# Memory attention: the low parts of the next head's second query tile between later additions, and another bank pair for one output part of the last head

**Profiler page.** How to read it: one execution, slowest core, us unless ns; L and a number is a source line. 1 busy time by engine, 2 the same in 40 slices (tenths; PEclk the granted TensorE clock), 3 DMA queues, 4 the chain that set the end, 5 groups by cost and what they waited for, 6 DMA issues and landing times.

```text
span 2942.1 us, 44372 instructions
## 1 busy us (share of the span) xinstructions
PE 2859.0 (97%) x18009; PEld 2787.4 (95%) x18009; DVE 1562.9 (53%) x1868; ACT 771.9 (26%) x1261; POOL 765.7 (26%) x350
## 2 busy tenths in 40 slices
PE   8999999999999999999999999999999999999996
PEld 8986799998999999999999999999899999999996
DVE  8867455555555444544463343555564555455444
ACT  5217644233311111111141111432341111111112
POOL 0106325222421211212251211521252211212213
PEclk9989999999999999999999999999999999999998
DMA  8274331110111111111111111121011111111111
GB/s 314 108 158 149 135 99 59 57 43 29 44 50 43 43 50 43 44 49 43 50 42 45 44 50 43 58 65 44 29 44 43 43 50 43 45 48 43 50 43 67
DMA packets 69132, 187.33 MB, mean 64 GB/s; under 512 B 7328, under 2 KB 25120, under 8 KB 67760
## 3 DMA queue, kind: packets, MB, share of 16 engines
q1 hardware_dynamic: 48928, 156.84, 15.8%
q10 hardware_dynamic: 20112, 29.19, 3.5%
HBM read 167.44 MB, written 21.59 MB: 64 GB/s over the span
## 4 chain that ended last, share of the span: by engine, by line
PE 84%; DVE 6%; POOL 4%; issue 3%; ACT 2%; DMA 1%; DVEq 0%; POOLq 0%; ACTq 0%; SPq 0%
PE PS L982 26%; PE PS L984 26%; PE PS L983 26%; POOL RSTD L1585 3%; PE PS L1126 2%; DVE G L859 1%; DVE X L889 1%; PE PS L1183 1%; PE PS L1146 0%; PE PS L1174 0%; PE PS L1326 0%; POOL WL L1576 0%; DVE HL L756 0%; DVE XQL L744 0%; DVE XQL L750 0%
## 5 line engine op out<-in xcount | busy, mean ns | idle before, releaser
L982 PE MATMUL PS<-XH,WH 128*128 128x352 f32 x3456 | 1119.8, 324 | 9.9 <-POOL WL L1576 4.3
L984 PE MATMUL PS<-XH,WL 128*128 128x352 f32 x3456 | 1112.0, 322 | 0.0
L983 PE MATMUL PS<-XL,WH 128*128 128x352 f32 x3456 | 1109.6, 321 | 0.0
L1576 POOL TENSOR_TENSOR WL<-WR,WH 128x1024 fp32r<-128x1024 f32 x216 | 527.0, 2441 | 1969.0 <-ACT WH L1673 1969.0
L982 PEld LDWEIGHTS PS<-XH,WH 128*128 128x128 f32 x3456 | 649.1, 188 | 16.7 <-POOL WL L1576 7.1
L983 PEld LDWEIGHTS PS<-XL,WH 128*128 128x128 f32 x3456 | 650.5, 188 | 0.8
L984 PEld LDWEIGHTS PS<-XH,WL 128*128 128x128 f32 x3456 | 651.1, 188 | 0.0
L1673 ACT ACTIVATE WH<-WR 128x1024 fp32r<-128x1024 f32 x216 | 228.6, 1060 | 1359.8 <-PE PS L984 1332.4
L982 PE MATMUL PS<-HH,WH 128*128 128x352 f32 x1662 | 540.3, 325 | 6.6 <-DVE X L806 3.3
L984 PE MATMUL PS<-HH,WL 128*128 128x352 f32 x1662 | 534.4, 322 | 0.0
L983 PE MATMUL PS<-HL,WH 128*128 128x352 f32 x1662 | 533.4, 321 | 0.0
(11 more groups left out here) (327 smaller groups left out, 2780.7 us busy)
## 6 DMA issues: line engine op xcount, KB each, us to landing
WR<-in_w SPq DMA_DIRECT2D x224, 512.0 KB, 3.2
WK<-in_w SPq DMA_DIRECT2D x16, 512.0 KB, 4.8
XR<-in_x ACTq DMA_DIRECT2D x8, 528.0 KB, 7.3
X<-in_x SPq DMA_DIRECT2D x8, 528.0 KB, 7.5
out_y<-X SPq DMA_DIRECT2D x8, 528.0 KB, 3.0
WX<-in_w SPq DMA_DIRECT2D x8, 512.0 KB, 5.7
CM<-scratch_cm SPq DMA_DIRECT2D x2, 2048.0 KB, 10.3
scratch_uj<-UJ ACTq DMA_DIRECT2D x1, 2128.0 KB, 7.0
```

The lines of the kernel that those rows point to most:

```text
L982: pe.matmul(out, h, rh, start=start, stop=False)
L983: pe.matmul(out, h, rl, start=False, stop=False)
L984: return pe.matmul(out, l, rh, start=False, stop=stop)
L1576: pool.tensor_tensor(WL[:, s, :], WR[:, s, :], WH[:, s, :].bitcast(F32), ALU.subtract).then_inc(w_lo, 1)
```

**Old kernel.**

- time, median of 3 (lowest, highest): 2943.57 us (2942.31, 2948.49)
- profiled execution: its own time, its span: 2943.91 us, 2942.1 us
- TensorE busy: 2859.0 us, 97%
- VectorE busy: 1562.9 us, 53%
- ScalarE busy: 771.9 us, 26%
- GpSimd busy: 765.7 us, 26%
- chain that ended last: PE 84%, DVE 6%, POOL 4%, issue 3%, ACT 2%, DMA 1%
- mean granted TensorE clock: 0.992 of full speed

**Computes.**

```python
def cross_attention(h, mem_k, mem_v, wq, wo):
    bsz, seq, _ = h.shape
    q = (h @ wq).reshape(bsz, seq, X_HEADS, X_HEAD_DIM)
    s = jnp.einsum('blhd,bmhd->bhlm', q, mem_k, preferred_element_type=F32) * (X_HEAD_DIM ** -0.5)
    p = jax.nn.softmax(s, axis=-1).astype(mem_v.dtype)
    o = jnp.einsum('bhlm,bmhd->blhd', p, mem_v).reshape(bsz, seq, D_MODEL)
    return o @ wo

# in each layer
h = rms_norm(x, p['norm_xattn'][layer])
x = x + cross_attention(h, mem_k[layer], mem_v[layer], p['xattn_wq'][layer], p['xattn_wo'][layer])
h = rms_norm(x, p['norm_ffn'][layer])
f, cf = conv_ffn(h, conv_ffn_prev[layer], p['ffn_w_up'][layer], p['ffn_conv_w'][layer], p['ffn_w_down'][layer])
x = x + f
```

**Patch.** It has two parts. On VectorE, `split` made the low part of both tiles of the next head's queries ahead of the third addition of a round (m == 2). Now only the first tile's is made there; the second tile's three chunks are made one by one ahead of the additions m = 4, 5 and 6. In the last head of a layer, the output part of columns 512 to 767 goes to banks 6 and 7 instead of 4 and 5, so that TensorE computes it ahead of the wait for `ola`, VectorE's reading of banks 4 and 5; the wait itself moves behind it, ahead of the output projection's first chunk. ScalarE and VectorE read that part from the new banks.

```diff
--- before.py
+++ after.py
@@ -739,11 +739,9 @@
                         dv.wait_ge(xc[l], i * 4 + ((0, 1, 0, 2, 3)[j] - 3))
                     dv.tensor_tensor(chunk(XQ[:, j // NCH, :], j % NCH), PS[:, bank, 0:CW], chunk(RSTD, j % NCH), ALU.mult).then_inc(xe[l].sem, 1)
 
-                def split(i):
+                def split_first(i):
                     dv.wait_ge(*ac.at("qh0", i))
                     dv.tensor_tensor(XQL[:, 0, :], XQ[:, 0, :], XQH[:, 0, :].bitcast(F32), ALU.subtract).then_inc(v.sem, 1)
-                    for x, c in ORDER:
-                        split_chunk(i, x, c)
 
                 def split_chunk(i, x, c):
                     dv.wait_ge(*ac.at("qh1" + x, i))
@@ -790,7 +788,7 @@
                             out_low(slice(0, 512), 4, ac.at("oha", i))
                     if more:
                         take(i + 1, 4, 6, tile)
-                    out_low(slice(512, 768), 4, ac.at("ohb", i))
+                    out_low(slice(512, 768), 4 if more else 6, ac.at("ohb", i))
                     out_low(slice(768, SEQ), 2, ac.at("ohc", i))
                     if more:
                         take(i + 1, 5, 7, tile + 1)
@@ -799,7 +797,9 @@
                     attend(i)
                     for m in range(KT):
                         if m == 2:
-                            split(i + 1)
+                            split_first(i + 1)
+                        if 4 <= m < 7:
+                            split_chunk(i + 1, *ORDER[m - 4])
                         dv.wait_ge(tile_done, i * 10 + (t0 + 5 + m))
                         if not (isinstance(i, int) and i == 0):
                             dv.wait_ge(add[q], i * 8 + (m - 7))
@@ -1332,11 +1332,14 @@
                             outputs(i, slice(0, 512), 0, 4, v.at("pl4", i))
                     if more:
                         half_chunk(i, 9)
-                    pe.wait_ge(*v.at("ola", i))
-                    outputs(i, slice(512, 768), 0, 4, v.at("pl6", i))
                     if more:
+                        pe.wait_ge(*v.at("ola", i))
+                        outputs(i, slice(512, 768), 0, 4, v.at("pl6", i))
                         half_chunk(i, 10)
                     else:
+
+                        outputs(i, slice(512, 768), 0, 6, v.at("pl6", i))
+                        pe.wait_ge(*v.at("ola", i))
                         first_output(n + 14, 0)
                     outputs(i, slice(768, SEQ), 0, 2, v.at("pl8", i))
                     if more:
@@ -1973,7 +1976,7 @@
                             out_high(slice(S0, TW), 4, te.at("Vs", i))
                         if k == 9:
                             out_high(slice(0, 512), 4, te.at("Va", i))
-                    out_high(slice(512, 768), 4, te.at("Vb", i))
+                    out_high(slice(512, 768), 4 if more else 6, te.at("Vb", i))
                     out_high(slice(768, SEQ), 2, te.at("Vc", i))
 
                 def round_(i):
```

**Predicted.** TensorE, busy for 97% of the span, was taken as the bound. Terms of -3.3, -2.8 and -1.7 us sum to -7.8, taken as -7.1 because the clock may fall anyway: 2936.5 us, range 2933.8 to 2940.0.

**Outcome.** The kernel needs nearly the same time, 0.35% less.

The changed kernel takes 2934.01 us, the median of nine runs (2929.94 to 2937.56), beside 2943.57 us for the kernel before, nine runs too. The ratio is 0.9965 with a 95% interval of 0.9956 to 0.9974: 10.3 us are won (7.7 to 13.0). The profiled execution took 2933.12 us with a span of 2931.3 us.

The account below looks back on a forecast made before the run.

Parts of the forecast that it names:

- What bounds the kernel: Whole kernel: TensorE, busy 97% of the span, bounds it; time won where it stands still around memory attention stays won.
- First part, six waits for the addition: Third addition of six rounds: TensorE waits once in each; moving three XQL pieces behind it gives -3.3 us.
- Moved pieces fit between the later additions: Later additions of a round: each takes 1.25 of 2.9 us, so one moved piece ahead of each fits.
- the way to a slower kernel: Moved piece collides with GpSimd's WL work, holding three additions by up to 2.4 us every round: 2950 us; slower: 0.03.
- Second part, twelve matmuls inside the wait: Last head of each layer: twelve matmuls of 256 columns run inside TensorE's wait, 1.4 us each time, -2.8 us.
- The clock, a term of 1.7 us: Layer 0's last head: with the wait about 1.0 us the clock, 0.52 before, stays up, -1.7 us; it may fall anyway.

Follow-up runs that it names:

- the first part alone: Kernel before with only the second query tile's low parts moved between later additions, last head as before: 2936.5 us beside 2939.08, ratio 0.9984.
- the second alone: Kernel before with only the last head's output part in banks 6 and 7 ahead of the wait: 2936.31 us beside 2939.08, ratio 0.9988.

**Why the prediction had the mechanism right and the size too small.**

The main cause of the measured gain of 10.3 us (ratio 0.9965, 0.9956 to 0.9974) is that TensorE, which is busy for 97% of the span, no longer stands still for VectorE: 5.07 us were won in the six rounds (the eight output tiles behind each of the first three heads of a layer), where TensorE no longer waits for VectorE's third addition, and 4.38 us in the last heads of the two layers, the latter with one fall of the clock that no longer occurs. These are distances between the same matmuls in the traces before and after. The forecast was a gain of 7.1 us and at most 9.8, so it came out too small.

**What bounds the kernel: right.** The prediction took any wait of TensorE that goes as time won in full. With the first part alone the kernel gained 4.7 us (1.8 to 7.6), with the second alone 3.5 us (1.2 to 6.2); the opposite, two more VectorE instructions ahead of the third addition, cost 40 us.

**First part, six waits for the addition, taken as 3.3 us: right cause, wrong size.** This is the step that failed, and with 1.8 of the 3.2 us by which the forecast fell short it is the largest error. The list of waits gives 0.55 us each, and the prediction took six of these as the whole loss. The distance of the matmul starts over a round fell by 0.77 to 0.95 us, 5.07 us in all; close around the six waits alone it is 0.79 to 0.85 us each. The wait in the third round of the kernel before shows why. TensorE, start and duration in us, with the idle time in brackets:

```profile
686.14 0.32 PE L984 MATMUL PS<-HH,WL 128*128 128x352 f32 x1
686.99 0.43 PE L982 MATMUL PS<-HH,WH 128*128 128x352 f32 x1 [0.52 <-DVE X L806]
687.26 0.32 PE L983 MATMUL PS<-HL,WH 128*128 128x352 f32 x1
687.42 0.32 PE L984 MATMUL PS<-HH,WL 128*128 128x352 f32 x1
```

In the stream matmuls start 0.16 us apart, though each is shown as 0.32 us long, since they overlap. Across the wait the starts lie 0.85 us apart, 0.69 more than in the stream, while the idle time in brackets is counted only from the modelled end of the last one and says 0.52. The next start comes 0.27 us later instead of 0.16, another 0.11. So a wait shown as 0.52 us costs 0.80. The Trainium skill, TensorE: Matmul & The Clock Gate, section "Step-by-step: what each phase is for", states that in a stream the drain of one matmul overlaps the fill of the next, and a single one can't hide its drain. By that the overlap is lost at each wait, and the 0.16 us between idle time and extra distance agree with it; but they rest on the modelled end, so only the distances between starts are a measurement. The last heads fit too: there the change moved and shortened a wait and left their number as it was, and the gain of 1.43 us in layer 1 is what the idle time lost (2.43 to 1.02 us).

**Moved pieces fit between the later additions: right.** Of the three moved pieces of a round one, the first, ran into GpSimd's WL and took 2.75 to 2.77 us instead of 0.52, in all six rounds. The prediction had named this as the way to a slower kernel, with three additions held. It was one, and the output tile of 2.9 us between an addition and the tile that needs its banks took it up: no wait for the addition is left in the trace. The Trainium skill, GPSIMD Engine Reference, section "Specifications", says that GpSimd shares its interfaces to SBUF with VectorE, with contention where a VectorE instruction has two SBUF inputs. The trace agrees: the piece has two, XQ and XQH, and the additions, with one input in PSUM, took 1.24 to 1.26 us in all 48 cases of the kernel before, also where GpSimd was at work (one at 551.83 us beside its instruction of 550.09 to 552.51).

**Second part, twelve matmuls inside the wait, taken as 2.8 us: right.** Layer 1, where the clock fell in neither kernel, gained 1.43 us, and 1.44 us with this part alone, beside 1.4 us predicted. The wait of 2.43 us became 1.02 us. With the output part in the new banks but behind the wait again the gain over the kernel before was 5.0 us, as for the first part alone (4.7 us), so the order counts and not the banks.

**The clock, a term of 1.7 us that was then cut to 1.0: too small as cut, and its size only partly known.** In layer 0's last head the kernel before ran at a granted clock of 0.52 behind the wait, near the lower of the two levels (1.2 of 2.4 GHz), and the changed kernel at 1.00; that head gained 2.95 us, 1.5 us more than layer 1's, so in this pair of executions the term of 1.7 us was about right. But this happens in one execution and not in another. Behind eight waits of 2.4 us in four profiled kernels the clock fell in four; behind six of 1.0 us in three profiled kernels it fell in none. The mean granted clock of the timed executions for which it was recorded tells more: 0.9921 for the 28 with the wait filled, 0.9912 for the 65 with it open (the first part alone among them, at 0.9909). The difference of 0.0009 of 2940 us is 2.7 us (an estimate; 1.6 to 3.8 by the scatter of the executions, and it takes every cycle not granted as time lost). The Trainium skill, TensorE: Matmul & The Clock Gate, section "What's actually happening", says that the activity monitor's count runs free of the kernel, so where a stretch of work or idleness falls in it varies; that the same wait was followed by half clock in some executions and not in others agrees with it. That the 2.7 us all come from the last heads was not shown: the clock also falls ahead of the first attention, where no edit acts, and there the two profiled executions differ as well (0.94 granted from 150 to 350 us in the kernel before, 0.95 in the changed one).

With these sizes the sum is 5.1 + 2.9 + 2.7 = 10.7 us, beside 10.3 (7.7 to 13.0) measured and 7.1 predicted. Timed a second time the same change gave 12.7 us (7 to 18). Another source isn't needed, and the two parts alone (4.7 and 3.5 us, 8.2 together) don't exceed their shares. The intervals of the times are too wide to exclude a further effect of a few us; that the parts act separately is shown by the traces, in which each part alone shortens the same stretches by the same amounts as the whole change does.

**What to carry to other kernels.**

Where a stream of matmuls is the bound, take the price of a wait from the distance of matmul starts across it less the distance in the stream, and not from the idle time shown: here 0.80 us stood behind 0.52, and many short waits are undervalued most. When work of a helper engine holds back the instruction that frees TensorE's output banks, spread it in pieces over the following instructions whose slack is longer than a piece, and reckon one collision with the other engines into that slack. At a place where TensorE waits for an output set to be read, look for matmuls behind the wait that could run into banks that are idle just there; they fill the wait, and they may keep the clock up as well.

**What the runs showed of the hardware that was not expected.**

- A wait in a stream of matmuls of 352 columns cost TensorE 0.24 to 0.28 us more than its idle time shows, at full clock: 0.16 us of overlap and 0.08 to 0.11 us at the next start behind it.
- The clock didn't fall only behind long waits. With the first part alone, with both parts but the output part behind the wait, and in a second profiled execution of the changed kernel, it also fell near the start of a last head, where the longest wait shown is 1.04 us and TensorE's matmuls are broken by waits for scores and transposes; with the first part alone it stood at 0.50 from 700 to 704 us. In the kernel before, the first execution of the changed one and the one with the second part alone it didn't fall there, though the same wait of 1.04 us is in the traces of the kernel before and of the changed one. What decides between the two cases was not found.
- With two more VectorE instructions ahead of the third addition the clock fell to half in each of the six waits of up to 5.3 us, and the added work cost more than itself: 2.5 us more per round became 6.7 us (40 us over six), by collision with GpSimd's work and by the clock.
- Between the two attentions (about 1160 us without an edit, at a granted clock of 1.00) the profiled executions differ from the kernel before by -3.6 to +2.7 us, and two executions of the same changed kernel by 2.7 us. A gain of 10 us in 2940 could be timed, but its parts had to be read from the traces.
